# Latent attention with normalised probabilities, and regrouped up projections

### What does this kernel compute?

```python
s  = jnp.einsum("bqhd,bkhd->bhqk", qblk, kf) * scale
pr = jax.nn.softmax(s, axis=-1)
o  = jnp.einsum("bhqk,bkhd->bqhd", pr, v)
...
x = x + o.reshape(bsz, seq, C_HEADS * C_V) @ w_out
...
x = x + jnp.square(jax.nn.relu(hf @ ffn_w1)) @ ffn_w2      # hf @ ffn_w1 is an up projection
```

### What does the change do?

GpSimd now multiplies each pair's probabilities in place by the reciprocal sums (four instructions of 128 rows by 256 columns), and the transposes wait for that. VectorE does it for the first pair. The reciprocals are taken for each pair, and the spreading, its transposes, the copy and the multiplication of the outputs are gone: the high and low parts of the outputs are read from PSUM. In `feature_stacked` the eight high products come first, then the eight low ones; the matmuls themselves are the same.

```diff
# GpSimd
-            for n in range(QUADS):
-                pool.wait_ge(S["c_rden_ready"], n + 1)
...
-                pool.tensor_copy(c_rdx, c_rden[:, :, 4 * n:4 * n + 4].unsqueeze(3).broadcast_to([P, NT, 4, CV])).then_inc(S["c_rdx_ready"], 1)
+            for p in range(1, PAIRS):
+                pool.wait_ge(S["c_rden_ready"], p + 1)
+                for e in range(2):
+                    for t in range(NT):
+                        share = c_p[:, p % 2, e, t * SEQ:(t + 1) * SEQ]
+                        pool.tensor_scalar(share, share, c_rden[:, t, 2 * p + e:2 * p + e + 1], 1.0, ALU.mult,
+                                           ALU.mult).then_inc(S["c_pn_ready"], 1)
# ScalarE: denominators() is gone
             def output_high(n):
-                act.wait_ge(S["c_of_ready"], n + 1)
-                act.activation(xT_hi[:, :, 2 * n:2 * n + 2, :], features(c_of), ACT.Copy).then_inc(S["c_oh"], 1)
+                act.wait_ge(S["c_o_psum"], 2 * n + 2)
+                act.activation(xT_hi[:, :, 2 * n:2 * n + 2, :], features(bank[0]), ACT.Copy).then_inc(S["c_oh"], 1)
# VectorE: output() is gone
-            def reciprocals(n):
-                dve.wait_ge(S["c_probs"], 8 * (n + 1))
-                hs = slice(4 * n, 4 * n + 4)
+            def reciprocals(p):
+                dve.wait_ge(S["c_probs"], 4 * (p + 1))
+                hs = slice(2 * p, 2 * p + 2)
+            def first_shares():
+                dve.wait_ge(S["c_rden_ready"], 1)
+                for e in range(2):
+                    for t in range(NT):
+                        share = c_p[:, 0, e, t * SEQ:(t + 1) * SEQ]
+                        dve.tensor_scalar(share, share, c_rden[:, t, e:e + 1], None, ALU.mult).then_inc(S["c_pn_ready"], 1)
             maxima(0)
             maxima(1)
+            reciprocals(0)
+            first_shares()
             low_upto(o[0].index + 1)
             rope_cos(1)
             transposed_p(0)
             rope_sin(1)
+            reciprocals(1)
             for n in range(1, QUADS):
-                reciprocals(n - 1)
                 maxima(2 * n)
                 maxima(2 * n + 1)
                 transposed_p(2 * n - 1)
+                reciprocals(2 * n)
                 if n < 3:
                     low_half(o[1], n - 1)
-                output(n - 1)
+                reciprocals(2 * n + 1)
+                output_low(n - 1)
                 transposed_p(2 * n)
-                output_low(n - 1)
# TensorE: denominators() is gone
             def transposed_p(p):
-                pe.wait_ge(S["c_probs"], 4 * (p + 1))
+                pe.wait_ge(S["c_pn_ready"], 4 * (p + 1))
             def outputs(p):
                 if p >= 2 and p % 2 == 0:
-                    pe.wait_ge(S["c_of_ready"], p // 2)
+                    pe.wait_ge(S["c_ol"], p // 2)
# TensorE, feature_stacked
                     for k in range(KT):
                         pe.matmul(bank[b + f], hi[:, k, f * P:(f + 1) * P], xT[:, k].rearrange("p s t c -> p (s t c)"),
                                   start=k == 0, stop=False)
+                    for k in range(KT):
                         last = pe.matmul(bank[b + f][:, 0:SEQ], lo[:, k, f * P:(f + 1) * P],
                                          xT[:, k, 0].rearrange("p t c -> p (t c)"), start=False, stop=k == KT - 1)
```

More of the change, by code:

```diff
@@ L304, in build @@
         c_csT = take(P, 2 * NT * P).rearrange("p (w t j a i) -> p w t j a i", w=2, t=NT, j=4, a=2)
-        c_R = x_norm[:, 0, 0:512]
-        c_of = x_norm[:, 0, 512:1024]
-        c_rdx = x_norm[:, 1, 0:512].rearrange("p (t h e) -> p t h e", t=NT, h=4)
         psum = ctx.enter_context(nc.psum_tensor("bank", [P, 8, 512], F32))
@@ L330, in build @@
             "c_vh c_vl c_v_psum c_v_ready c_k_psum c_k_ready c_qn_psum c_qn_ready c_raw_ready c_swap_psum c_rope_ready "
-            "c_krT_psum c_krT_ready c_scores c_nmax c_probs c_pt_psum c_pt_ready c_rden_ready c_rdx_ready c_R_psum c_R_ready "
-            "c_o_psum c_of_ready c_oh c_ol "
+            "c_krT_psum c_krT_ready c_scores c_nmax c_probs c_pt_psum c_pt_ready c_rden_ready c_pn_ready "
+            "c_o_psum c_oh c_ol "
             "out_stored"
@@ L668, in _ @@
             next_gain(5)
-            for n in range(QUADS):
-                pool.wait_ge(S["c_rden_ready"], n + 1)
-                if n:
-                    pool.wait_ge(S["c_R_psum"], n)
-                pool.tensor_copy(c_rdx, c_rden[:, :, 4 * n:4 * n + 4].unsqueeze(3).broadcast_to([P, NT, 4, CV])).then_inc(S["c_rdx_ready"], 1)
+            for p in range(1, PAIRS):
[5 more added lines that the diff above has]
+                                           ALU.mult).then_inc(S["c_pn_ready"], 1)
             norm((7, 0), (7, 1))
@@ L1184, in _ @@
                 probabilities(2 * n + 1)
-                denominators(n - 1)
                 output_high(n - 1)
             split[0] = o[1].index + 1
-            denominators(QUADS - 1)
             high_upto(o[2].index + 1)
@@ L1913, in transposed_p @@
                 dve.tensor_copy(c_pT[:, p % 2].rearrange("p e k c -> p e (k c)"), psum[:, 2:4]).then_inc(S["c_pt_ready"], 1)
[L1915 to L1920, removed]
             def output_low(n):
@@ L1924, in output_low @@
                 k = slice(2 * n, 2 * n + 2)
-                dve.tensor_tensor(xT_lo[:, :, k, :], features(c_of), xT_hi[:, :, k, :].bitcast(F32),
+                dve.tensor_tensor(xT_lo[:, :, k, :], features(bank[0]), xT_hi[:, :, k, :].bitcast(F32),
                                   ALU.subtract).then_inc(S["c_ol"], 1)
@@ L1938, in _ @@
                 transposed_p(2 * n - 1)
+                reciprocals(2 * n)
                 if n < 3:
                     low_half(o[1], n - 1)
-                output(n - 1)
+                reciprocals(2 * n + 1)
+                output_low(n - 1)
                 transposed_p(2 * n)
-                output_low(n - 1)
             split[0] = o[1].index + 1
-            reciprocals(QUADS - 1)
             transposed_p(PAIRS - 1)
-            output(QUADS - 1)
             low_upto(o[2].index + 1)
@@ L2629, in transposed_p @@
                 last.then_inc(S["c_pt_psum"], 1)
[L2631 to L2640, removed]
             def outputs(p):
```

### Where does the old version spend its time?

One profiled execution on the slowest core, in us unless ns is written; L12 is line 12 of the kernel. 1 busy time (PEld: TensorE's weight loads), 2 busy tenths in 40 slices (PEclk: granted clock), 3 DMA queues, 4 the chain that ended last, 5 costly groups with the idle time before them and its releaser, 6 DMA issues.

```text
span 850.5 us, 12739 instructions
## 1 busy us (share of the span) xinstructions
PE 836.6 (98%) x5026; PEld 726.8 (85%) x5026; DVE 581.6 (68%) x622; ACT 434.5 (51%) x584; POOL 51.4 (6%) x117
## 2 busy tenths in 40 slices
PE   8999999999999999999999999999999999999996
PEld 8877988888888899989888888999867988888885
DVE  5897656665658689886866666677587476666663
ACT  6676544344435687645544444446664454444431
POOL 2100000000000214200000000013000000000000
PEclk9999999999999999999999999999999999999999
DMA  9744354645564585444756665444424276555511
GB/s 336 272 148 162 124 199 154 226 162 196 176 220 152 174 274 198 124 174 140 249 196 197 197 197 195 139 148 145 170 64 156 93 248 197 189 179 183 192 46 50
DMA packets 92361, 149.79 MB, mean 176 GB/s; under 512 B 4541, under 2 KB 71629, under 8 KB 91809
## 3 DMA queue, kind: packets, MB, share of 16 engines
q1 hardware_dynamic: 90608, 143.90, 50.4%
q0 software_dynamic: 1424, 5.07, 1.8%
q10 hardware_dynamic: 288, 0.27, 0.1%
HBM read 148.15 MB, written 1.06 MB: 175 GB/s over the span
## 4 chain that ended last, share of the span: by engine, by line
PE 86%; DVE 7%; ACT 2%; DMA 2%; issue 1%; SPq 1%; POOL 0%; DVEq 0%; POOLq 0%; ACTq 0%
PE bank L1965 18%; PE bank L1966 18%; PE bank L1967 18%; PE bank L1993 18%; PE bank L1995 9%; DVE w_lo L1216 2%; DMA w_raw<-laid_swa_w_in_blocks 2%; DVE arena L1590 2%; ACT arena L1162 1%; PE bank L2048 1%; PE bank L2154 1%; PE bank L2173 1%; DVE arena L1899 1%; PE bank L2652 0%; ACT w_hi L695 0%
## 5 line engine op out<-in xcount | busy, mean ns | idle before, releaser
L1216 DVE TENSOR_TENSOR w_lo<-w_raw,w_hi 128x2048 fp32r<-128x2048 f32 (+2 forms) x126 | 282.5, 2248 | 64.9 <-ACT w_hi L695 64.9
L695 ACT ACTIVATE w_hi<-w_raw 128x2048 fp32r<-128x2048 f32 (+1 forms) x128 | 239.6, 1878 | 55.5 <-PE bank L1967 41.0
L1993 PE MATMUL bank<-xT,w_hi 128*128 128x512 f32 x640 | 227.3, 398 | 0.0
L1995 PE MATMUL bank<-xT,w_lo 128*128 128x256 f32 x640 | 179.6, 281 | 0.0
L1993 PEld LDWEIGHTS bank<-xT,w_hi 128*128 128x128 f32 x640 | 120.3, 188 | 29.5
L1965 PE MATMUL bank<-w_hi,ff_hi 128*128 128x512 f32 x344 | 134.7, 392 | 0.0
L1966 PE MATMUL bank<-w_lo,ff_hi 128*128 128x512 f32 x344 | 134.3, 390 | 0.0
L1967 PE MATMUL bank<-w_hi,ff_lo 128*128 128x512 f32 x344 | 134.0, 390 | 0.0
L1965 PE MATMUL bank<-xT,w_hi 128*128 128x256 f32 (+1 forms) x428 | 122.9, 287 | 1.1 <-DVE arena L1663 0.6
L1995 PEld LDWEIGHTS bank<-xT,w_lo 128*128 128x128 f32 x640 | 120.9, 189 | 1.2
L1967 PE MATMUL bank<-xT,w_lo 128*128 128x256 f32 (+1 forms) x428 | 121.0, 283 | 0.0
(11 more groups left out here) (274 smaller groups left out, 905.8 us busy)
## 6 DMA issues: line engine op xcount, KB each, us to landing
w_raw<-in_ffn_w SPq DMA_DIRECT2D x64, 1024.0 KB, 5.3
w_raw<-in_ffn_w_gate_up SPq DMA_DIRECT2D x22, 1024.0 KB, 5.1
w_raw<-in_ab_w_in SPq DMA_DIRECT2D x12, 1024.0 KB, 7.2
w_raw<-in_ffn_w_down SPq DMA_DIRECT2D x11, 1024.0 KB, 5.0
w_raw<-in_swa_w_out SPq DMA_DIRECT2D x4, 1024.0 KB, 6.8
w_raw<-in_ab_w_out SPq DMA_DIRECT2D x4, 1024.0 KB, 4.9
w_raw<-in_c_w_out SPq DMA_DIRECT2D x4, 1024.0 KB, 5.1
w_raw<-laid_swa_w_in_blocks SPq DMA_DIRECT2D x3, 1024.0 KB, 14.0
```

Source lines behind the costliest of these rows:

```text
L695: act.activation(view(w_hi, ch), view(w_raw, ch), ACT.Copy).then_inc(S["hi_done"], 1)
L1216: dve.tensor_tensor(view(w_lo, ch), view(w_raw, ch), view(w_hi, ch).bitcast(F32), ALU.subtract).then_inc(S["lo_done"], 1)
L1993: pe.matmul(bank[b + f], hi[:, k, f * P:(f + 1) * P], xT[:, k].rearrange("p s t c -> p (s t c)"), start=k == 0, stop=False)
L1995: last = pe.matmul(bank[b + f][:, 0:SEQ], lo[:, k, f * P:(f + 1) * P], xT[:, k, 0].rearrange("p t c -> p (t c)"), start=False, stop=k == K ...
```

### What were the times without the change?

| what | value |
|---|---|
| median of 3 runs | 852.47 us (851.77 to 852.49) |
| profiled execution, its own time | 852.27 us |
| its span in the trace | 850.5 us |
| TensorE busy | 836.6 us (98%) |
| GpSimd busy | 51.4 us (6%) |
| chain that ended last | TensorE 86%, VectorE 7%, ScalarE 2% |
| up projections, high part (L1993) | 640 matmuls, 227.3 us busy |
| up projections, low part (L1995) | 640 matmuls, 179.6 us busy |
| transposes of the reciprocals (L2638) | 16 matmuls, 2.6 us busy |
| granted TensorE clock | 0.999 |

### What happened to the run time?

Change in run time: +0.52%.

The kernel got slower: 856.88 us against 852.12 us, medians of five runs each. The ratio is 1.0052, with a 95% interval of 1.0039 to 1.0064. The profiled execution took 856.88 us, its span is 855.2 us, and the mean granted clock of TensorE is 0.994 (0.999 before).

The account below looks back on a forecast made before the run. The prediction took TensorE to bound the kernel nearly everywhere. About 5.0 us lost in the attention less 2.5 us saved in the up projections gave +2.5 us, about 855 us, in a range of 849.5 to 860 us.

Parts of the forecast that it names:

- the attention: Attention part of the change: forecast about 5 us longer, from two full rounds, the opening and the end.
- the up projections: Up projections: grouping products of one width saves 0 to 0.0055 us a pair, over 640 pairs 0 to 3.5, likeliest 2.5 us.
- the mechanism of the forecast: Attention: a pair's transposes now wait for exponentials, a reciprocal and four GpSimd multiplications, delaying the next rotary product.
- The plain duration of a multiplication: Attention, GpSimd: estimated 0.5 us for 256 columns, 2 us a pair.
- The place of the reciprocal: Attention: a round's first reciprocal stands in VectorE's order behind the copy ending 5.9 us into the round, and takes 0.2 us.
- The rounds: Attention: 9.1 us to the next rotary product, 1.1 us more than now, in two full rounds 2.2 us.
- The opening: Attention's start: VectorE's first four multiplications push back weight split, rotary work and second reciprocal, with GpSimd's 2 us behind; loses 3.3 us.
- The end: End of the attention: gives back 0.4 us.
- The strongest way to the other side: Multiplications about 0.3 us, copy earlier, rounds at most 8 us, up projections' full 3.5 us: near 849.5 us; faster's chance 0.25.

### Why was the prediction right in its direction and short in its size?

The forecast was 855 us, slower by about 2.5 us, as the sum of 5 us lost in the attention and 2.5 us won in the up projections. Measured were 4.8 us: the attention's change alone made the kernel 8.6 us slower, and the regrouped up projections alone made it 3.4 us faster.

**The main cause** is that GpSimd's four multiplications of a pair stand between the exponentials and the transposes, and the transposes stand ahead of the next rotary scores in TensorE's order. With those multiplications left out (seven of the eight pairs then stay unnormalised), and everything else of the change kept, the kernel took 849.66 us instead of 856.88: they cost 7.2 us, with all that hangs on them. TensorE waited for them four times, 6.6 us in all. This was the mechanism of the forecast. Its size left out two things that come with the multiplications, a collision of VectorE with GpSimd and falls of TensorE's clock.

**The plain duration of a multiplication was right.** It was put at 0.5 us, between a copy of 512 columns in 0.61 us and one-column scalings of 0.3 us; 0.476 us is the median measured. The place of the reciprocal behind the copy in VectorE's order was right too: the multiplications of a round were forecast to begin 6.1 us into it, and in the round of 9.73 us they began after 5.92.

**The rounds were mis-sized.** The forecast had each round (from one group of rotary products to the next) 1.1 us longer, with 2 us for a pair's four multiplications; the round from the third to the fourth group grew from 7.99 to 9.73 us, by 1.7, and the four took 2.74 us. What was missed is that VectorE and GpSimd would meet. In two rounds VectorE's split of half a weight block (128x1024, 1.2 us) starts 0.2 us ahead of the first multiplication, which then takes 1.37 us. With the split moved behind a later copy all 28 multiplications took 0.471 to 0.487 us, and the kernel 854.49 us, 2.4 us less. The Trainium skill, on the page "SBUF — State Buffer", section "Who interferes with whom", says that a VectorE instruction with two inputs in SBUF contends with a GpSimd instruction that reads SBUF, and that the order of issue decides which of the two is blocked. The trace agrees: the split has both inputs in SBUF and started first, at 619.56 us. It ended at 620.75, and the multiplication, shown from 619.74 on, ended at 621.11, 0.36 us later, so that most of its 0.476 us lay behind the split.

**The clock was not in the sum at all.** In the changed kernel's profile the granted clock fell to 0.50 twice in the attention, once behind 2.35 us of idle time and once behind 1.82 us, and eight transposes then took 1.88 us instead of 1.09. With a few spare products (matmuls whose results are used nowhere) in TensorE's waits the clock stayed at 1.00 and the attention's stretch was 2.4 us shorter: 0.9 us in the round of the first fall, 1.6 us behind the second. The kernel took 855.49 us, 1.4 us less, which by the times alone is not clear of noise.

**The two together account for what the attention lost beyond the forecast in this profile.** Up to the transposes of pair 6 the attention took 9.4 us longer in the profile. Without the 2.4 us of the clock and two times 0.9 us of blocked multiplications, 5.2 us are left, against the forecast's 5; this sum is an estimate, as no run took out both.

**The opening** (up to the third group of rotary products) was forecast to lose 3.3 us. From the first group to the second it was 8.78 us instead of 8.29; the round behind it lasted 12.55 us instead of 7.84, in all 5.2 us. VectorE's own multiplications for the first pair were nearly as estimated (1.14 us against about 1, with 1.49 us of idle TensorE). The excess of 1.9 us is close to the same two causes, 0.9 us for the blocked multiplication of pair 2 (counted from 0) and 0.9 us for the first fall of the clock. TensorE's longest wait, 2.35 us for pair 1, has neither: the pair's exponentials were done at 610.47 us, but its reciprocal came only at 614.23, behind a split of a whole weight block, a copy and the rotary work in VectorE's order. The forecast had named this order; no run moved the reciprocal ahead.

**The end** was to give back 0.4 us. It gave nothing: counted from the first rotary products, the output projection's first part began 9.4 us later than before, and its second part, behind the outputs of the last pair, 9.4 us later as well.

**The up projections** were put at 0 to 3.5 us, likeliest 2.5. Alone they won 3.4 us. A pair takes 0.3475 us instead of 0.3525 when the products of one width run together.

The strongest way to the other side, multiplications of 0.3 us and rounds of at most 8 us, did not come about: they took 0.476 us in the median. Without any multiplication on GpSimd the later round was 7.84 us; what multiplications of 0.3 us would have made of it no run shows.

### What carries over to other kernels?

Where one engine's program order ties the next round to the last step of this one, an extra step ahead of that last step is paid for, even on an engine that is idle for 90% of the time: here 2.74 us of multiplications made the later round 1.9 us longer (9.73 us against 7.84 without them). Before work is given to GpSimd, look at what VectorE does at that moment: the price of an operation alone says little if a two-input VectorE operation starts just ahead of it. And where TensorE's waits grow to about 2 us, as they did here, look at the granted clock as well as the wait.

### What did the runs show of the hardware that was not expected?

Alternating products of 512 and of 256 columns cost 0.3525 us a pair, where eight of each in a row cost 0.228 + 0.119 = 0.347 us. The gain was confirmed by a kernel with nothing else changed (3.4 us over 640 pairs); why the change of width costs about 5 ns was not settled.

The falls of the clock were no fixed part of the kernel: the profile of the changed kernel has two in the attention, that of the attention's change alone has one, and that with the split moved has one, all with waits of the same kind. An idle stretch of 2.34 us at the same place had no fall behind it in the profile of the attention's change alone. With spare products, and with the multiplications left out, there was none.

The changed kernel's runs spread from 855.38 to 857.51 us, while those before stayed within 851.62 to 852.49. The clock may be a part of this (the slowest run has the lowest mean clock, 0.991), but it was not shown to be the cause: two runs at 0.996 took 855.38 and 856.99 us. The work ahead of the attention, which is the same in the changed kernel and in those with the multiplications left out, the split moved or spare products, varies as well: its end, the first rotary products, came at 602.22 to 604.39 us.
